# Float32 squares of the first eight chunks, added in pairs by VectorE ahead of the ones matmul in the tile-by-tile passes

## The diff under test

In a tile-by-tile pass the squares of chunks 0 to 7 go to float32 buffers (the three of `T2` and the two of `LT`, which are free there) in place of the bf16 ones. VectorE adds them two by two into a bf16 buffer, and one ones matmul sums each pair, so a tile has 12 ones matmuls in place of 16. The pair adds are queued on VectorE in steps 2, 4, 6 and 8. Each ones matmul is placed three chunks behind the step that queued it, after that chunk's projection.

```diff
--- before.py
+++ after.py
@@ -33,6 +33,7 @@
 NHS = 2
 NST = 3
 NB1 = 4
+NPAIR = 4
 PADM = 8
 PADU = 5
 ND = PADM + 1
@@ -310,11 +311,10 @@
         act(q4(B1[bi], m1 - m0), xs(c, t, lo), AF.Square, [("x", c, t)], [("B1", bi)], scale=float(D ** -0.5))
         return bi
 
-    def stat_mm(c, t, lo, bi):
+    def stat_sum(t, lo, bi, first, last):
         m0, m1 = geo.tile(t, lo)
         n = 4 * (m1 - m0)
-        mm(ps[6 + t % 2][:, :n], ones[:], B1[bi][:, :n], c == 0, c == KC - 1,
-           [("ones",), ("B1", bi)], [("ps", 6 + t % 2)])
+        mm(ps[6 + t % 2][:, :n], ones[:], B1[bi][:, :n], first, last, [("ones",), ("B1", bi)], [("ps", 6 + t % 2)])
 
     def queue_norm(t, lo, g_fn, dst_key, after=None):
         m0, m1 = geo.tile(t, lo)
@@ -355,26 +355,36 @@
             nr = 8 - NWK - NHS
             wl.append(ring_load(blk, len(ks), 256) if ip < nr else extra_load(blk, len(ks), 256, ip - nr))
         late = []
+        sq = []
         for t in range(3):
             for i in range(KC):
                 bank = main_bank()
                 proj(wl[i // 2], (i % 2) * 128, MIXR, "mix", ks, t, lo, bank)
+                idx = t * KC + i
+                while late and late[0][0] <= idx:
+                    late.pop(0)[1]()
                 m0, m1 = geo.tile(t, lo)
                 tt(xs(i, t, lo), q4(ps[bank], m1 - m0), xs(i, t, lo), ALU.add, [("ps", bank), ("x", i, t)],
                    [("x", i, t)])
-                bi = square(i, t, lo)
-                late.append(lambda i=i, t=t, bi=bi: stat_mm(i, t, lo, bi))
+                if i < 2 * NPAIR:
+                    si = rot("sq", 5)
+                    sq.append((T2[si], ("T2", si)) if si < 3 else (LT[si - 3], ("LT", si - 3)))
+                    act(q4(sq[-1][0], m1 - m0), xs(i, t, lo), AF.Square, [("x", i, t)], [sq[-1][1]],
+                        scale=float(D ** -0.5))
+                else:
+                    bi = square(i, t, lo)
+                    late.append((idx + 3, lambda t=t, bi=bi, last=(i == KC - 1): stat_sum(t, lo, bi, False, last)))
+                if len(sq) >= 3 or (sq and i >= 2 * NPAIR):
+                    (b0, k0), (b1, k1) = sq.pop(0), sq.pop(0)
+                    bi = rot("b1", NB1)
+                    n = m1 - m0
+                    tt(q4(B1[bi], n), q4(b0, n), q4(b1, n), ALU.add, [k0, k1], [("B1", bi)])
+                    late.append((idx + 3, lambda t=t, bi=bi, first=(i == 2): stat_sum(t, lo, bi, first, False)))
                 if i == KC - 1:
-                    late.append(lambda t=t: queue_norm(t, lo, g_fn, dst_key,
-                                                       None if after is None else (lambda c, t=t: after(t, c))))
-                if len(late) > 3 or (t < 2 and len(late) > 2):
-                    late.pop(0)()
-                    if len(late) > 3:
-                        late.pop(0)()
+                    late.append((idx + 3, lambda t=t: queue_norm(
+                        t, lo, g_fn, dst_key, None if after is None else (lambda c, t=t: after(t, c)))))
                 fill(2 if i % 4 == 0 else 1)
-            if t < 2:
-                pass
-        return late
+        return [fn for _, fn in late]
 
     STEPS = [(0, 0), (1, 0), (0, 1), (1, 1), (0, 2), (1, 2)]
 
```

## The program it belongs to

```python
def _rmsnorm(x, g):
    xf = x.astype(jnp.float32)
    y = xf * lax.rsqrt(jnp.mean(xf * xf, axis=-1, keepdims=True) + EPS)
    return (y * g.astype(jnp.float32)).astype(x.dtype)

def _layer(...):
    h = _rmsnorm(x, norm_mix)
    ...                                  # three token mixers on h @ w_in -> mix
    x = x + mix @ w_out
    h2 = _rmsnorm(x, norm_ffn)
    f = silu(h2 @ w_gate) * (h2 @ w_up)
    return x + f @ w_down
```

## Baseline

| what | value |
|---|---|
| median of 3 runs | 5588.61 us (5585.23 to 5656.38) |
| time of the profiled execution | 5587.16 us |
| span of the profiled execution, slowest core (core 5) | 5585.6 us |
| spans of all cores | 5575.5 to 5585.6 us |
| TensorE busy | 5480.6 us, 98% |
| VectorE busy | 1947.6 us, 35% |
| ScalarE busy | 901.6 us, 16% |
| chain that ended last | TensorE 93%, VectorE 4%, DMA 1%, issue 1% |
| ones matmuls on the squares | 456, 133.6 us busy (their records overlap) |

### Its profile

The page is one execution under the profiler, slowest core; times in us unless marked ns, Lnnn a source line. Parts: engine busy times, 40 slices in busy tenths (PEclk is TensorE's granted clock), DMA queues, the critical chain, the costliest instruction groups (busy, mean ns, idle before and its releaser), DMA issues.

```text
span 5585.6 us, 93236 instructions; the slowest of 8 cores (5575.5 to 5585.6 us)
## 1 busy us (share of the span) xinstructions
PE 5480.6 (98%) x36432; PEld 3560.7 (64%) x36432; DVE 1947.6 (35%) x4006; ACT 901.6 (16%) x1786; POOL 838.1 (15%) x784
## 2 busy tenths in 40 slices
PE   5999999999999999999999999999999999999998
PEld 3656666666665666666666666666666666666665
DVE  6665121112566512121256651211127653212124
ACT  2412000000242200000024220000004312000102
POOL 0111111111111111111111111111111111111110
PEclk8999999999999999999999999999999999999999
DMA  7666777777576577787866767778786686888786
GB/s 127 68 82 68 67 72 70 74 68 74 63 82 82 63 75 75 70 77 69 77 70 75 85 71 72 75 73 79 71 86 70 70 94 58 76 80 79 74 79 117
DMA packets 1440662, 426.47 MB, mean 76 GB/s; under 512 B 1317856, under 2 KB 1439712, under 8 KB 1440224
## 3 DMA queue, kind: packets, MB, share of 16 engines
q0 software_dynamic: 1407168, 382.26, 70.4%
q1 hardware_dynamic: 28832, 31.93, 2.0%
q10 hardware_dynamic: 4224, 6.23, 0.4%
HBM read 784.41 MB, written 18.15 MB: 144 GB/s over the span
## 4 chain that ended last, share of the span: by engine, by line
PE 93%; DVE 4%; issue 1%; DMA 1%; ACT 0%; DVEq 0%; POOLq 0%; ACTq 0%; POOL 0%; SPq 0%
PE ps L253 93%; DVE t L235 1%; DMA ring<-w_in 1%; DVE wk L244 1%; DVE rc L241 0%; DVE lt L247 0%; DVE rc L238 0%; DVE wk L235 0%; DMA x<-xT 0%; DVE x L241 0%; ACT t L232 0%; DVEq L135 0%; DVE sm L507 0%; ACT mix L232 0%; ACT L232 0%
## 5 line engine op out<-in xcount | busy, mean ns | idle before, releaser
L253 PE MATMUL ps<-h,ring 128*128 128x380 bf16 (+8 forms) x23424 | 3571.1, 314 | 40.3 <-DVE h L241 14.8
L253 PEld LDWEIGHTS ps<-h,ring 128*128 128x128 bf16 x23424 | 2291.1, 98 | 1281.6 <-issue 56.0
L253 PE MATMUL ps<-mix,ring 128*128 128x380 bf16 (+5 forms) x9600 | 1462.6, 313 | 0.0
L253 PEld LDWEIGHTS ps<-mix,ring 128*128 128x128 bf16 x9600 | 938.1, 98 | 503.7
L235 DVE TENSOR_TENSOR mix<-ps,t 128x352 bf16<-128x352 f32 (+4 forms) x528 | 277.8, 526 | 2182.7 <-PE ps L253 2182.7
L235 DVE TENSOR_TENSOR x<-ps,x 128x380 f32<-128x380 f32 (+5 forms) x1152 | 605.8, 526 | 1028.2 <-PE ps L253 1027.3
L232 ACT ACTIVATE t<-ps 128x380 f32<-128x380 f32 (+9 forms) x672 | 312.6, 466 | 3510.9 <-PE ps L253 3510.2
L256 POOL DMA_DIRECT2D ring<-w_up x176 | 201.0, 1142 | 1735.9 <-PE ps L253 1735.9
L256 POOL DMA_DIRECT2D ring<-w_down x204 | 204.1, 1000 | 950.3 <-PE ps L253 950.3
L256 POOL DMA_DIRECT2D ring<-w_in x136 | 155.6, 1145 | 1109.7 <-PE ps L253 1070.3
L256 POOL DMA_DIRECT2D ring<-w_gate x176 | 200.9, 1141 | 523.1 <-PE ps L253 523.1
(11 more groups left out here) (57 smaller groups left out, 1171.1 us busy)
## 6 DMA issues: line engine op xcount, KB each, us to landing
ring<-w_gate POOLq DMA_DIRECT2D x176, 512.0 KB, 7.9
ring<-w_up POOLq DMA_DIRECT2D x176, 512.0 KB, 7.1
ring<-w_down POOLq DMA_DIRECT2D x192, 384.0 KB, 6.3
ring<-w_in POOLq DMA_DIRECT2D x136, 512.0 KB, 8.0
ring<-w_out POOLq DMA_DIRECT2D x44, 512.0 KB, 6.4
wk<-w_out POOLq DMA_DIRECT2D x12, 512.0 KB, 10.8
ring<-w_down POOLq DMA_DIRECT2D x12, 512.0 KB, 7.8
wk<-w_down POOLq DMA_DIRECT2D x12, 512.0 KB, 11.7
```

The costliest lines, as they stand in the source:

```text
L253: P.op("pe", lambda e: e.matmul(out, lhsT, rhs, start=start, stop=stop), reads, writes)
```

## Expected

TensorE was taken to bound the kernel where the change acts, busy 23.00 of 23 us in all three tiles. 5588.6 less 14.4 for 96 ones matmuls plus 1.4 for stalls gave 5575.6 us, range 5566 to 5592.

## Timing with the edit

The edit hardly moved the run time (-0.24%).

The changed kernel takes 5574.66 us (median of 15 runs) beside 5588.03 us for the kernel before (15 runs, taken together): 13.4 us less, ratio 0.9976 with a 95% interval of 0.9968 to 0.9983, so 9.5 to 17.9 us.

What follows compares the result with a forecast made beforehand.

Steps and rivals of the forecast that it cites:

- the narrower first tile: First tile of the odd cores, on average 306 columns: 0.130 us per ones matmul (an estimate), for 32 of the 96.
- VectorE's free time: 13.5, 5.6 and 3.7 us free in the pass's three tiles, against 1.9 us a tile for four pair adds.
- stalls behind the reciprocal: After VectorE's 2.35 us reciprocal early in second and third tiles: 0 to 6 us over 16 tiles, 1 to 2 likely.
- the prediction's nearly 4 us: Delay behind the reciprocal that four PSUM banks and the lag of three chunks allow, so few stalls were expected.
- the other side: Behind the reciprocal VectorE falls over three chunks back; 1.6 us in each of 16 tiles gives 25.6 us back, ending at 5600.
- the end: The last tile's norm at the program's end, said to stay the same.

## Afterwards

### Why the prediction was right

It gave 5575.6 us, within 5566 to 5592; 5574.66 us was measured. The mechanism was right as well as the number, but the interval of the gain, 9.5 to 17.9 us, is too wide to show an agreement to 1 us: that is in part luck.

**Main cause.** The kernel is faster by 13.4 us because TensorE, which sets the time in these passes, runs 96 ones matmuls fewer. This was shown and not only argued: with every added operation left in and the four taken matmuls of each tile put back into a bank that nobody reads, the kernel took 5590.98 us, ratio 0.9999 (0.9988 to 1.0011) to the kernel before (5590.28 us on that chip). With the ones matmuls only moved to three chunks behind and no pairs, the ratio was 1.0 (0.9989 to 1.0011). In both, the pass ahead of layer 2 took 69.95 us on core 5, as before, where the changed kernel took 68.46. So neither the order nor the float32 squares have a part in it that can be measured.

**The price of a matmul.** The prediction took 0.161 us for 380 columns, from nine matmuls in 1.45 us, and an estimated 0.130 us for the narrower first tile, 14.4 us for 96. The measured 13.4 us are 0.14 us each, net of the new waits. The Trainium skill, "VectorE: DVE Perf Modes", in its section on the TRN2 errata, gives a matmul 6 cycles beside its columns at 2.4 GHz; for 380 columns that is an estimate of 0.161 us, and the trace agrees (1.45/9).

**The adds are off the path.** The prediction said that VectorE's free time would hold four adds of 0.46 us a tile. A pair add holds VectorE for 0.47 us. With the adds in and the matmuls put back, the waits of its residual adds for TensorE shrank by 42.6 us on core 5 (1027.3 to 984.7), 0.44 us for each of 96 adds, and the kernel took no longer: the added work went into idle time.

**The stalls.** The prediction set 0 to 6 us for stalls behind the reciprocal, 1.4 in its sum; the 14.4 us expected less the 13.4 measured leave 1.0, within the interval of the ratio. In the pass ahead of layer 2, 12 matmuls at 0.161, 0.159 (376 columns, 1.43/9) and an estimated 0.149 us (352, by columns) are worth 1.88 us, and the pass became 1.49 us shorter, so 0.39 us went into waits (0.14 us shows as idle, since a matmul's record covers 0.16 us more than its distance to the next); in the first pass 1.77 us were gained. By the distances between matmuls on core 5, the eight passes together became 13.2 us shorter and lost 1.2 us more to waits than before: 0.4 in this pass, 0.6 in the last one, about 0.1 or less in each of the others. So the size was right, and the place and the way only in part: the prediction looked behind the reciprocal, at PSUM banks and at pair matmuls that wait for their adds, but in the changed kernel TensorE waited for the squares of single chunks, which follow a late residual add, and half of the waits came at the program's end.

The room behind the reciprocal was also smaller than the prediction's nearly 4 us from four banks and a lag of three chunks. From the start of a residual add to its ones matmul there are still the add, the square and the steps between them, 1.35 us where the chain ran without other delay (1506.57 to 1507.92, in the kernel with seven pairs). In the changed kernel the ones matmul of chunk 9 was due 4.18 us after the end of that chunk's projection (1469.79 to 1473.97), which leaves some 2.8 us, and VectorE's add was 2.85 us behind (1472.64). By that alone the matmul would have waited under 0.1 us; the rest came from the square, which began 0.28 us later than most do after their adds (0.43 us in place of 0.15), and what held it is not shown.

**How near the other side was.** The prediction's way to a slower kernel, VectorE more than three chunks behind, is real, and only a little away. With each add done twice, two runs took 5603.5 and 5604.0 us (the kernel before: 5590.28), and there projections did wait for banks and pair matmuls for their adds. With seven pairs in place of four the gain was 11.0 us (ratio 0.998, 0.997 to 0.999) and not the 23 to 25 that 168 fewer matmuls are worth at this price; its pass ahead of layer 2 took 68.46 us, exactly as with four pairs. To count VectorE's free time by tile (3.7 us in the fullest) therefore says too much: 21 adds a pass need only 9 more than 12, some 4 us over three tiles, and that was enough to use up all that the nine further matmuls gave. Of the 1.8 us by which TensorE's matmuls came late in that pass, 1.4 stand at its end, ahead of the last three ones matmuls: the last residual add started 2.76 us behind its projection, where it was 0.61 us with four pairs and 0.11 us in the kernel before. VectorE had not worked off its backlog when the third tile was over.

**The end of the program.** The prediction left the end as it was. On core 5 VectorE is behind there now, and the last two ones matmuls each wait 0.66 us for a square:

```profile
5552.49 0.53 PE L254 MATMUL ps<-b,ones_sb 128*128 128x376 bf16 x2
...
5553.68 0.32 PE L254 MATMUL ps<-b,ones_sb 128*128 128x376 bf16 x1 [0.66 <-ACT b L233]
...
5554.66 0.32 PE L254 MATMUL ps<-b,ones_sb 128*128 128x376 bf16 x1 [0.66 <-ACT b L233]
```

In the kernel before only the last one waited:

```profile
5566.24 0.64 PE L253 MATMUL ps<-b,ones_sb 128*128 128x376 bf16 x3
...
5567.93 0.32 PE L253 MATMUL ps<-b,ones_sb 128*128 128x376 bf16 x1 [1.04 <-ACT b L232]
```

From the ones matmul behind the last projection to the last one it took 1.69 us then (5566.24 to 5567.93) and takes 2.17 now (5552.49 to 5554.66), so about half a microsecond of the gain is lost.

### What to carry to other kernels

Where TensorE is busy without a gap, a reduction by ones matmuls can be thinned by adding operands ahead of it on an engine with idle time; the gain is the distance between matmuls times their number, less the new waits, here 14.4 less some 1.2 us, and the test is to put the matmuls back and see the gain vanish. Count the idle time of the helping engine not as a mean over the tile but from its longest block on (here a reciprocal of 2.35 us) to the end of the stage, and take off the chain that TensorE waits for (residual add, square, ones matmul, 1.35 us): four pairs fitted, seven gained nothing more. In the list of waits, ask of the engine named what it was itself waiting for; here ScalarE's squares stood for a late VectorE.

### What the runs showed of the hardware that was not expected

Two VectorE operations of 380 float32 columns that do not depend on each other start 0.46 to 0.47 us apart, although the record of each lasts 0.54 to 0.55 us. Two adds that write the same buffer, the second waiting for the first, as in the kernel with each add done twice, hold the engine for 1.12 us, 0.18 us more than twice 0.47. The Trainium skill, "VectorE: DVE Perf Modes", in its section on the TRN2 errata, gives a float32 add of N elements (N + 151) cycles at 0.96 GHz, by which an estimate for 380 is 0.553 us; the trace agrees for the record, but the adds in a dense queue here come at the shorter distance.
